# Gated linear attention: products of two heads on row and column halves of TensorE's array

## The edit

Scaled queries are stored two heads to a tile, as the keys are, without zeros. Score products and outputs of a pair of heads are issued in turn, one on rows 0 to 63 of the array, the other on rows 64 to 127. State products use 64 columns of weights and write only the head's own 64 rows; two chunks, on the two row halves, are issued in turn before one wait. Waits and the order of jobs are fitted to pairs; the square sums of the first pair of heads move behind job 17, and that of head 2 behind job 18.

```diff
-        g_qd = tiles(19, 4)
+        g_qd = tiles(19, 2)
...
-            def gla_products(h):
+            def gla_products(c2):
                 for t in range(QT):
                     c = slice(t * P, t * P + P)
-                    ins = mm((s_ps + s_ps)[h][:, c], g_ki[:, h // 2, c], g_qd[:, h, c], start=True, stop=True)
+                    for h in (2 * c2, 2 * c2 + 1):
+                        r = slice(64 * (h % 2), 64 * (h % 2) + 64)
+                        ins = mm((s_ps + s_ps)[h][:, c], g_ki[r, c2, c], g_qd[r, c2, c], start=True, stop=True)
                 ins.then_inc(s("gla_att"), 1)
-            for h in range(3):
-                gla_products(h)
+            gla_products(0)
             in2_jobs(12, 1)
             pe.wait_ge(s("at_ready"), 1)
-            gla_products(3)
+            gla_products(1)
             pe.wait_ge(s("get_ready"), 2)
-            for n in range(7):
-                if n in (2, 4, 6):
-                    in2_jobs(12 + n // 2, 1)
-                if n >= 2:
-                    pe.wait_ge(s("state_taken"), n - 1)
-                r = slice(64 * (n % 2), 64 * (n % 2) + 64)
+            for m in range(4):
+                if m >= 1:
+                    in2_jobs(12 + m, 1)
+                    pe.wait_ge(s("state_taken"), 2 * m)
                 for h in range(4):
-                    ins = mm(t_ps[n % 2][:, h * P:h * P + P], g_ke[r, n // 2, h // 2 * P:h // 2 * P + P],
-                             g_vt[h][r, n // 2, :], start=True, stop=True)
+                    out_r = slice(64 * (h % 2), 64 * (h % 2) + 64)
+                    for n in (2 * m, 2 * m + 1)[0:1 if m == 3 else 2]:
+                        r = slice(64 * (n % 2), 64 * (n % 2) + 64)
+                        ins = mm(t_ps[n % 2][out_r, h * P:h * P + P], g_ke[r, m, h * 64:h * 64 + 64],
+                                 g_vt[h][r, m, :], start=True, stop=True)
                 ins.then_inc(s("state_mm"), 1)
...
-            for h in range(4):
-                ps = (o_ps, s_ps[1])[h % 2]
-                pe.wait_ge(s("at_ready"), h + 1)
-                if h == 2:
+            for c2 in range(2):
+                pe.wait_ge(s("at_ready"), 2 * c2 + 2)
+                if c2 == 1:
                     in2_jobs(17, 1)
-                if h >= 2:
-                    pe.wait_ge(s("go_ready"), h - 1)
-                    pe.wait_ge(s("go_sq"), h - 1)
-                for t in range(QT):
-                    c = slice(t * P, t * P + P)
-                    mm(ps[:, c], g_vt[h][:, t, :], g_at[h][:, c], start=t == 0, stop=False,
-                       skip_group_check=True)
+                    go_square_sum(0)
+                    go_square_sum(1)
+                    pe.wait_ge(s("go_ready"), 2)
+                    pe.wait_ge(s("go_sq"), 2)
+                for half in range(2):
+                    h = 2 * c2 + half
+                    for t in range(QT):
+                        c = slice(t * P, t * P + P)
+                        mm((o_ps, s_ps[1])[half][:, c], g_vt[h][:, t, :], g_at[h][:, c], start=t == 0, stop=False,
+                           skip_group_check=True)
                 for n in range(1, 8):
-                    ins = mm(ps[:, 64 * n:64 * n + 64], g_st[:, h // 2, n, :], g_qd[:, h, 64 * n:64 * n + 64],
-                             start=False, stop=n == 7, skip_group_check=True)
-                ins.then_inc(s("go_mm"), 1)
-                if h >= 1:
-                    go_square_sum(h - 1)
+                    for half in range(2):
+                        r = slice(64 * half, 64 * half + 64)
+                        c = slice(64 * n, 64 * n + 64)
+                        ins = mm((o_ps, s_ps[1])[half][:, c], g_st[r, c2, n, :], g_qd[r, c2, c],
+                                 start=False, stop=n == 7, skip_group_check=True)
+                        if n == 7:
+                            ins.then_inc(s("go_mm"), 1)
             in2_jobs(18, 1)
+            go_square_sum(2)
             go_square_sum(3)
...
-            did(v.memset(g_qd, 0.0))
...
-                did(stt(g_qd[0:64, 2 * c, :], in2[0:64, c, :], 0.125, g_e[0:64, :]))
-                did(stt(g_qd[64:128, 2 * c + 1, :], in2[64:128, c, :], 0.125, g_e[64:128, :]))
+                did(stt(g_qd[:, c, :], in2[:, c, :], 0.125, g_e))
...
-                if h == 3:
+                if h == 2:
                     take_in2(12)
-                dve.wait_ge(s("gla_att"), h + 1)
+                dve.wait_ge(s("gla_att"), h // 2 + 1)
...
-                dve.wait_ge(s("state_mm"), n + 1)
+                dve.wait_ge(s("state_mm"), n // 2 + 1)
```

## The computation

```python
bcum = jnp.cumsum(heads(log_a, GLA_DK), axis=3)
b_last = bcum[:, :, :, -1:, :]
q_dec = qh * jnp.exp(bcum)          # qh is q / 8
k_inv = kh * jnp.exp(-bcum)
k_to_end = kh * jnp.exp(b_last - bcum)
att = jnp.where(causal, jnp.einsum('bhnik,bhnjk->bhnij', q_dec, k_inv), 0.0)
o_intra = jnp.einsum('bhnij,bhnjv->bhniv', att, vh)
kv = jnp.einsum('bhnck,bhncv->nbhkv', k_to_end, vh)
decay = jnp.exp(b_last[:, :, :, 0, :]).transpose(2, 0, 1, 3)

def step(S, inp):
    d, kv_n = inp
    return d[..., None] * S + kv_n, S

_, S_prev = lax.scan(step, S0, (decay, kv))
o_inter = jnp.einsum('bhnck,nbhkv->bhncv', q_dec, S_prev)
o = o_intra + o_inter               # then a norm per head, a gain and a gate
```

## Where the time went without the edit

| | |
|---|---|
| median of three runs | 1689.66 us (1686.69 to 1690.32) |
| profiled execution, its own time | 1688.9 us |
| its span in the profile | 1687.1 us |
| TensorE busy | 1644.8 us, 97% of the span |
| VectorE, ScalarE, GpSimd busy | 722.6, 676.9, 795.2 us |
| mean granted clock of TensorE | 0.994 |
| stretch of the changed products | 983 to 1046 us |

### Its profile

How to read it: one execution, slowest core, us unless ns; L and a number is a source line. 1 busy time by engine, 2 the same in 40 slices (tenths; PEclk the granted TensorE clock), 3 DMA queues, 4 the chain that set the end, 5 groups by cost and what they waited for, 6 DMA issues and landing times.

```text
span 1687.1 us, 22625 instructions
## 1 busy us (share of the span) xinstructions
PE 1644.8 (97%) x7638; PEld 1342.3 (80%) x7638; DVE 722.6 (43%) x1361; ACT 676.9 (40%) x1090; POOL 795.2 (47%) x1060
## 2 busy tenths in 40 slices
PE   6999999999999999999999999899999999999997
PEld 5787777777888888888888888688988888888885
DVE  5498886544233211212123531733223452353354
ACT  5324675444333432323233432733553442343342
POOL 5245563222445554555455542045644565555463
PEclk9999999999999999999999999999999999999998
DMA  5122232111333233322333222023332333223231
GB/s 185 54 76 82 88 94 63 39 49 51 125 100 93 95 100 92 104 91 99 91 106 99 76 88 75 1 78 122 116 110 75 89 98 109 79 99 112 88 99 63
DMA packets 45109, 149.77 MB, mean 89 GB/s; under 512 B 4648, under 2 KB 7856, under 8 KB 45040
## 3 DMA queue, kind: packets, MB, share of 16 engines
q1 hardware_dynamic: 38016, 138.43, 26.1%
q10 hardware_dynamic: 7024, 10.41, 1.8%
HBM read 146.58 MB, written 2.11 MB: 88 GB/s over the span
## 4 chain that ended last, share of the span: by engine, by line
PE 88%; DVE 8%; ACT 1%; issue 1%; DMA 0%; ACTq 0%; DVEq 0%
PE job L315 25%; PE job L317 25%; PE job L316 25%; PE o L478 2%; PE score L449 2%; DVE arena L1454 1%; DVE arena L1345 1%; DVE arena L1348 1%; DVE small L1451 1%; PE job L733 1%; PE score L394 1%; DVE arena L1780 1%; PE score L424 1%; PE score L699 1%; DVE arena L1496 1%
## 5 line engine op out<-in xcount | busy, mean ns | idle before, releaser
L286 POOL TENSOR_TENSOR w_lo<-w_raw,w_hi 128x256 fp32r<-128x256 f32 x1056 | 795.0, 786 | 866.2 <-ACT w_hi L813 865.7
L315 PE MATMUL job<-a_hi,w_hi 128*128 128x512 f32 (+1 forms) x1120 | 432.6, 386 | 10.0 <-POOL w_lo L286 9.8
L317 PE MATMUL job<-a_hi,w_lo 128*128 128x512 f32 (+1 forms) x1120 | 423.8, 378 | 0.0
L316 PE MATMUL job<-a_lo,w_hi 128*128 128x512 f32 (+1 forms) x1120 | 423.5, 378 | 0.0
L813 ACT ACTIVATE w_hi<-w_raw 128x1024 fp32r<-128x1024 f32 x264 | 275.0, 1050 | 263.8 <-PE job L317 254.8
L315 PE MATMUL job<-b_hi,w_hi 128*128 128x512 f32 x952 | 374.9, 394 | 0.0
L317 PE MATMUL job<-b_hi,w_lo 128*128 128x512 f32 x952 | 370.9, 390 | 0.0
L316 PE MATMUL job<-b_lo,w_hi 128*128 128x512 f32 x952 | 370.5, 389 | 0.0
L315 PEld LDWEIGHTS job<-a_hi,w_hi 128*128 128x128 f32 x1120 | 211.6, 189 | 51.0 <-DVE a_lo L1345 10.8
L317 PEld LDWEIGHTS job<-a_hi,w_lo 128*128 128x128 f32 x1120 | 211.5, 189 | 39.9
L316 PEld LDWEIGHTS job<-a_lo,w_hi 128*128 128x128 f32 x1120 | 211.7, 189 | 39.6 <-issue 2.2
(11 more groups left out here) (250 smaller groups left out, 1351.8 us busy)
## 6 DMA issues: line engine op xcount, KB each, us to landing
w_raw<-w_all SPq DMA_DIRECT2D x264, 512.0 KB, 3.4
arena<-x_t ACTq DMA_DIRECT2D x8, 512.0 KB, 5.9
out_t<-arena ACTq DMA_DIRECT2D x8, 256.0 KB, 2.2
arena<-rg_w ACTq DMA_DIRECT2D x4, 256.0 KB, 2.8
arena<-row_table ACTq DMA_DIRECT2D x1, 1024.0 KB, 5.1
arena<-mem_t ACTq DMA_DIRECT2D x1, 1024.0 KB, 6.4
arena<-consts ACTq DMA_DIRECT2D x1, 384.0 KB, 3.9
cst<-consts ACTq DMA_DIRECT2D x1, 260.0 KB, 7.7
```

The lines of the kernel that those rows point to most:

```text
L286: nc.gpsimd.tensor_tensor(w_lo[:, sl, c], raw[:, sl, c], w_hi[:, sl, c].bitcast(F32), ALU.subtract).then_inc(s("lo_ready"), 1)
L315: mm(ps[:, 0:n], w_hi[:, sl, c], hi[:, kt, 0:n], start=kt == 0, stop=False)
L316: mm(ps[:, 0:n], w_hi[:, sl, c], lo[:, kt, 0:n], start=False, stop=False)
L317: ins = mm(ps[:, 0:n], w_lo[:, sl, c], hi[:, kt, 0:n], start=False, stop=kt == last)
```

## Timing with the edit

Change in run time: -0.44%.

The changed kernel takes 1681.06 us (median of six runs, 1678.71 to 1682.79), the one before on the same chip 1688.5 us (1686.69 to 1690.32). The ratio is 0.9956, 95% interval 0.9946 to 0.9967: 7.4 us faster.

What follows compares the result with a forecast made beforehand. The prediction took TensorE to bound the stretch from 983 to 1046 us. Its only net term was 6 us from overlapping halves, 1689.7 - 6, with the square sums cancelling; it forecast 1683.5 us, range 1679 to 1690.

Steps and rivals of the forecast that it cites:

- Does a TensorE win reach the end?: Stretch from 983 to 1046 us: TensorE is busy for 63.00 of 63.00 us, so whatever its instructions lose shortens the kernel.
- the work saved on VectorE: VectorE loses a memset and two half-height operations; it already waits 11.7 us for state products, so worth nothing.
- Are fewer rows cheaper?: Changed products on TensorE: weight loads take 187 ns on 64 rows against 192 on 128, so fewer rows alone win nothing.
- the weight load sets the pace: Output instructions with 64 streamed columns cost about as much as score instructions with 128, so the load seems to decide.
- Was there a sign of the overlap before?: The gain must come from two array halves loading and multiplying side by side; no row read shows that.
- The mis-sized term: Score, state and output products cost 16.8 us, 8.4 with full overlap; some three quarters of that gain taken, 6 us.
- The quarter: Part of the 8.4 us gain on the changed products left out, since overlap may not be full; 6 us remained.
- The square sums: Two sums behind the last projection instead of one: about 0.7 us may return in the tail and leave the stretch before.
- The way to the slower side: Halves' loads and products stay sequential and late square sums delay the chain 0.7 us or more: near 1691 us; slower 0.07.

## Afterwards

### Why the prediction was right, and where its sum was off

The forecast was 1683.5 us, some 6 us below the 1689.7 us measured until then; measured were 1681.06 against 1688.5 us, 7.4 us faster. The direction and the mechanism were right, and the size of the gain was not. (The prediction's own sum, 1689.7 - 6, is 1683.7 us; no term of it stands for the last 0.2 us.)

**The main cause.** TensorE was busy without a break around the score, state and output products of the mixer, so what they lost shortened the kernel. They went from 15.6 to 8.0 us because neighbouring instructions on different halves of the array run at the same time. In the changed kernel the two heads' output instructions start within 0.01 us of each other, a pair every 0.11 us, where before one came every 0.11 us. The stretch from the first score product to the first spread of the norms (the matmuls behind the last projection) fell from 62.2 to 54.7 us: within the spread of the runs, that is all of the 7.4 us. With the products put back in their old shapes, scores and outputs on the whole array, but the new order of projections, waits and heads kept, the kernel took 1687.87 us (ratio 1.0001 to before) and the stretch 62.0 us. With the half-array products kept but issued head after head and chunk after chunk, so that neighbours share a row half, it took 1685.84 us (ratio 0.9981): scores and outputs lost most of their gain, and the states, which alternate between column halves in that order too, kept theirs (0.61 us for 16).

**Does a TensorE win reach the end?** The prediction said that the stretch is bound by TensorE, and that the work saved on VectorE is worth nothing. Both held. VectorE still waits 8.0 us for state products (11.7 before), TensorE has no new wait in the stretch, and the 7.6 us of the products cover all that the stretch won, 7.5 us.

**Are fewer rows cheaper?** It said no, from weight loads of 187 ns on 64 rows against 192 on 128. Right: with neighbours on the same row half, 16 score instructions took 1.64 us, against 1.79 us on the whole array. Even that small difference came from the few instructions at the border between the two heads, which overlapped. Eight state instructions on one row half took 1.09 us, more than eight score instructions on the whole array, 0.89. But that the weight load sets the pace, as the prediction read, is not shown: with 64 columns of weights a load took 132 ns instead of 187, and one quarter of the array still started an instruction only every 0.11 us.

**Was there a sign of the overlap before?** The prediction said that no row it had read shows two halves side by side. The trace of the kernel before does: its state products came chunk after chunk on alternate row halves, 8 on one half took 1.09 us, and 8 more on the other half only 0.55 us more (1.64 for 16), and at the border between them instructions of the two halves start within 0.01 us of each other.

**The mis-sized term.** The prediction put the products at 16.8 us and their halving at 8.4 us, and took some three quarters of that, 6 us, in case the overlap was not full. The products gained 7.6 us. Three things in the term were off.
- The quarter was taken off for nothing: inside a group the overlap is complete, with starts within 0.01 us. This is the main miss.
- The 16.8 us, busy times of groups, was 1.2 us too much: the same products last 15.6 us when each piece is counted once, so halving them is worth 7.8 us.
- The products were not halved. The states fell to 0.40 (6.01 to 2.38 us), because two row halves and two column halves work at once: four parts. That is 0.6 us more than halving. With state weights put back to 128 columns, rows still halved, they took 4.16 us. The scores and outputs fell only to 0.61 and 0.57, 0.8 us less than halving. There a cost per group remains: 8 pairs at 0.11 us are 0.89 us, and a group of 16 score instructions takes 1.09; a group of outputs, 14 pairs, takes 1.71 us, where 14 instructions one by one took 1.51 before. So about 0.2 us go with each of the four groups that now stand on halves between work on the whole array.

That the states' surplus and the shortfall of scores and outputs nearly cancel, so that the gain came out at about half of 15.6 us, is luck.

The Trainium skill's page "TensorEngine Tiling (Array Packing)", section Tiling Modes, states that tiles load and multiply in parallel and that a change of tiling mode drains the array. The traces here agree with the first: starts within 0.01 us of each other. They fit the second: about 0.2 us per group between work on the whole array, while 16 state instructions right behind scores of the same shape (state weights of 128 columns, rows halved) took 0.89 us, no more than their 8 pairs. What the time per group consists of, no run shows.

**The square sums.** It expected that two sums behind the last projection instead of one would bring 0.7 us there and take as much away before. Measured: from the end of the last projection to the first spread 0.95 us before (one sum, hidden while VectorE reads the last projection's result, 0.69 us) and 1.69 us after; the sum that moved, 0.84 us, had stood in the stretch before. The two cancel, and the run with the old shapes in the new order shows it: a stretch of 62.0 against 62.2 us. The way to the slower side, with halves that run one behind the other, did not come about.

### What to carry to other kernels

Small products that each use half the rows or columns gain nothing by being small; they gain when neighbours in program order stand on different halves, so the loop over halves goes innermost. Where both the contraction and the weights' columns are 64, four parts can work at once, and the order mattered less here: state products in chunk order, neighbours on alternating column halves, kept their 0.61 us for 16. For the size of such a win take the time from the start of one group to the start of the next, since busy times of groups that run at once are counted twice; set against it the 0.2 us or so that were measured here for each group of half-array products between whole-array work.

### What the runs showed of the hardware that was not expected

- The column halves on one row half also run side by side: 8 state instructions on one row half took 1.09 us with weights of 128 columns and 0.58 us with 64, alternating. With 16 on four quarters it took 0.60 us, so beside the first row half the second was nearly free.
- Instructions on different halves start out of program order. With all outputs of one head before those of the other, the second head's first instruction started with the eleventh of the first head's fourteen, ahead of three that stand before it in the program. It reached no further: the first ten ran alone, 0.11 us apart.
- Products into alternating banks of PSUM on the whole array do not overlap at all (0.22 us for two), and float32 instructions with 2, 64 or 128 streamed columns and weights of 128 columns all come about 0.11 us apart. The Trainium skill, page "TensorE: Matmul & The Clock Gate", section "LDWEIGHTS (loading the stationary operand)", gives a load's time in nanoseconds as its columns over 1.2, whatever the rows; an estimate from it is 107 ns for 128 columns and 53 ns for 64. The pace here agrees for 128, 0.11 us. It does not for 64: one quarter of the array, with 64 columns of weights, also starts an instruction every 0.11 us, though its loads are shorter (132 ns in the row below, against 187 with 128 columns). So what sets the pace stays open.

```profile
L572 PEld LDWEIGHTS turn<-arena 64*64 64x64 f32 x56 | 1.7, 132 | 1.2 <-issue 1.1
```

- Where eight instructions on one row half are followed by eight on the other, some overlap appears at the border only: in the run with head after head, 16 scores took 1.64 us and not 1.79.
